# One rounded 256-column product per chunk of tokens for a pair's selection and its gates

### What does this kernel compute?

```python
def grouped_moe(x, router_w, router_bias, w_gate_up, w_down):
    t = x.reshape(-1, D)
    scores = jax.nn.sigmoid((t @ router_w).astype(jnp.float32))
    ...  # top 2 of 16 experts, both in the best group: top_idx
    sel = jnp.take_along_axis(scores, top_idx, -1)
    weights = sel / jnp.sum(sel, -1, keepdims=True)
    gates = jnp.sum(jax.nn.one_hot(top_idx, N_EXPERTS, dtype=jnp.float32) * weights[..., None], 1)
    h = jnp.einsum('td,edf->tef', t, w_gate_up)
    a = jax.nn.silu(h[..., :D_EXPERT]) * h[..., D_EXPERT:] * gates[..., None].astype(h.dtype)
    y = jnp.einsum('tef,efd->td', a, w_down)
    return y.reshape(B, S, D)
```

### Which lines change?

The constant tile `pick` holds three blocks of 128 columns. The middle one is the identity; the outer two begin with 16 columns of the rounded gates (`gate_hi`) and 16 of what the rounding left (`gate_lo`), one outer block for each chunk. One rounded (fp32r) product per chunk, of 256 columns, multiplies the chunk's selection by the identity and by its gates at once, without summing over the chunks. ScalarE then adds the four parts of each slot's gate (two chunks, high and low) with an accumulating copy, and copies `of_slot` from the bank's middle. VectorE fills `pick` with three copies once, and splits the gates with four small steps per layer.

```diff
--- before.py
+++ after.py
@@ -232,6 +232,10 @@
         rw = sb("rw", [P, DK * NE + 16])
         small = sb("small", [P, 512])
         overflow = sb("overflow", [P, 1], I32)
+
+        pick = sb("pick", [P, 3 * P], F32R)
+        picked = [pick[:, 0:2 * P], pick[:, P:3 * P]]
+        gate_hi, gate_lo = ([pick[:, o + n:o + n + NE] for o in (0, 2 * P)] for n in (0, NE))
 
         with ExitStack() as turn:
             proj = turn.enter_context(nc.sbuf_tensor("sb_proj", [P, NC, IN2], F32))
@@ -340,7 +344,7 @@
         slot_of = take(32).rearrange("p (c e) -> p c e", c=NC)
         ss2, rms2, ss_raw1, ss_raw2 = take(2), take(2), take(4), take(4)
         rden = take(16)
-        slot_gates = take(PAIRS)
+        slot_gates, gate_parts = take(PAIRS), take(4)
 
 
         bank = [ctx.enter_context(nc.psum_tensor(f"bank{i}", [P, 512], F32)) for i in range(8)]
@@ -1207,7 +1211,7 @@
                                     i.then_inc(F[done[e]].sem, 1)
 
                 def pair_slots(p):
-                    to = [in_slot[:, ch, 2 * p:2 * p + 2, :].rearrange("p e n -> p (e n)").bitcast(F32) for ch in range(NC)]
+                    to = [in_slot[:, ch, 2 * p:2 * p + 2, :].rearrange("p e n -> p (e n)") for ch in range(NC)]
                     if p == 0:
                         wait(F, "gates", l, 1)
                         wait(F, "in_slot", l, 4)
@@ -1216,9 +1220,7 @@
                     elif p <= 3:
                         wait(F, "xg_d", l, 5 + 2 * p)
                     for ch in range(NC):
-                        nc.tensor.transpose(bank[5][:, ch * P:ch * P + P], to[ch], ident)
-                    for ch in range(NC):
-                        i = nc.tensor.matmul(bank[5][:, T:T + 2], to[ch], gates[:, ch, 2 * p:2 * p + 2], start=ch == 0, stop=ch == 1)
+                        i = nc.tensor.matmul(bank[5][:, ch * T:ch * T + T], to[ch], picked[ch], start=True, stop=True)
                     i.then_inc(F["slot"].sem, 1)
 
                 def late_gather(k):
@@ -1778,8 +1780,9 @@
                         nc.scalar.activation(pair_sg, bank[4][:, 0:FE], ACT.Silu).then_inc(F["sg"].sem, 1)
                         wait(F, "slot", l, p + 1)
                         for e, r in enumerate((slice(0, CAP), slice(CAP, P))):
-                            nc.scalar.activation(slot_gates[r, p:p + 1], bank[5][r, T + e:T + e + 1], ACT.Copy)
-                        nc.scalar.activation(of_slot[p], bank[5][:, 0:T], ACT.Copy).then_inc(F["of_slot"].sem, 1)
+                            parts = bank[5][r, :].rearrange("p (c n e) -> p c n e", c=4, e=NE)[:, 0::3, 0:2, 2 * p + e]
+                            nc.scalar.activation(gate_parts[r, :].rearrange("p (c n) -> p c n", c=NC), parts, ACT.Copy, accum_out=slot_gates[r, p:p + 1])
+                        nc.scalar.activation(of_slot[p], bank[5][:, P:3 * P], ACT.Copy).then_inc(F["of_slot"].sem, 1)
                         for nh in range(2) if p else ():
                             if p == PAIRS - 1:
                                 following(1, (nh,))
@@ -2039,6 +2042,9 @@
                 if l == DEPTH - 1:
                     layer_columns(0, VECTORS2, cur2, 7 * DEPTH).then_inc(G["cur"].sem, 1)
                 dve.wait_ge(set_up.sem, 1)
+                if l == 0:
+                    for n in range(3):
+                        nc.vector.tensor_copy(pick[:, n * P:n * P + P], ident)
                 ts(nsink[:, 0:12].rearrange("p (c h) -> p c h", c=NC), sinks[:, bass.ds(l, 1), :].to_broadcast([P, NC, SWH]),
                    -1.0, None, ALU.mult).then_inc(F["cur"].sem, 1)
 
@@ -2250,7 +2256,13 @@
                 step(tt(gates, scores, hot, ALU.mult))
                 step(nc.vector.tensor_reduce(gsum, gates, axis=AX.X, op=ALU.add))
                 step(nc.vector.reciprocal(grec, gsum))
-                tt(gates, gates, grec.unsqueeze(2).to_broadcast([P, NC, 16]), ALU.mult).then_inc(F["gates"].sem, 1)
+                step(tt(gates, gates, grec.unsqueeze(2).to_broadcast([P, NC, 16]), ALU.mult))
+                for ch in range(NC):
+                    nc.vector.tensor_copy(gate_hi[ch], gates[:, ch, :])
+                dve.drain()
+                for ch in range(NC):
+                    i = tt(gate_lo[ch], gates[:, ch, :], gate_hi[ch].bitcast(F32), ALU.subtract)
+                i.then_inc(F["gates"].sem, 1)
                 slots(1, 0)
                 slots(1, 1)
                 dve.drain()
```

### What does the profiler show before the change?

How to read it: one execution, slowest core, us unless ns; L and a number is a source line. 1 busy time by engine, 2 the same in 40 slices (tenths; PEclk the granted TensorE clock), 3 DMA queues, 4 the chain that set the end, 5 groups by cost and what they waited for, 6 DMA issues and landing times.

```text
span 1562.9 us, 20467 instructions
## 1 busy us (share of the span) xinstructions
PE 1532.9 (98%) x7540; PEld 1172.9 (75%) x7540; DVE 834.0 (53%) x1115; ACT 705.7 (45%) x1147; POOL 89.0 (6%) x159
## 2 busy tenths in 40 slices
PE   8999999999999999999999999999999999999998
PEld 7876444877544688888888888888888888888886
DVE  4665215576421755555667555555555556755554
ACT  5662112583212544445474544454444546554443
POOL 2420000050000000001000000000000020000000
PEclk9999999999999999999999999999999999999999
DMA  7536997455699655656435655546555652655551
GB/s 245 205 122 258 410 415 276 164 172 205 277 416 416 221 189 188 190 187 214 143 129 178 206 188 188 188 136 214 188 188 188 209 175 95 215 188 186 187 190 56
DMA packets 165986, 328.31 MB, mean 210 GB/s; under 512 B 8874, under 2 KB 106896, under 8 KB 152992
## 3 DMA queue, kind: packets, MB, share of 16 engines
q1 hardware_dynamic: 164992, 323.52, 59.6%
q0 software_dynamic: 928, 3.89, 0.8%
HBM read 326.33 MB, written 1.05 MB: 209 GB/s over the span
## 4 chain that ended last, share of the span: by engine, by line
PE 91%; DMA 3%; DVE 2%; ACT 2%; issue 1%; DVEq 0%; POOL 0%; SPq 0%; POOLq 0%; ACTq 0%
PE bank L440 23%; PE bank L442 23%; PE bank L441 23%; PE bank L1204 6%; PE bank L1252 3%; DMA sb_xT<-exp_w_down 2%; PE bank L839 1%; PE bank L1164 1%; DMA sb_raw<-w_in 1%; PE bank L1165 1%; PE bank L868 1%; PE bank L1260 1%; PE bank L1261 1%; PE bank L916 1%; ACT sb_whi L429 1%
## 5 line engine op out<-in xcount | busy, mean ns | idle before, releaser
L436 DVE TENSOR_TENSOR sb_wlo<-sb_raw,sb_whi 128x1024 fp32r<-128x1024 f32 (+2 forms) x419 | 483.2, 1196 | 341.7 <-ACT sb_whi L429 338.0
L429 ACT ACTIVATE sb_whi<-sb_raw 128x1024 fp32r<-128x1024 f32 (+2 forms) x419 | 408.0, 1027 | 316.5 <-PE bank L442 304.2
L440 PE MATMUL bank<-sb_whi,sb_op_hi 128*128 128x512 f32 (+2 forms) x1216 | 475.4, 391 | 6.7 <-DVE sb_op_lo L1994 3.5
L442 PE MATMUL bank<-sb_whi,sb_op_lo 128*128 128x512 f32 (+2 forms) x1216 | 467.9, 385 | 0.0
L441 PE MATMUL bank<-sb_wlo,sb_op_hi 128*128 128x512 f32 (+2 forms) x1216 | 467.0, 384 | 0.0
L440 PEld LDWEIGHTS bank<-sb_whi,sb_op_hi 128*128 128x128 f32 x1216 | 228.8, 188 | 53.5 <-issue 4.2
L442 PEld LDWEIGHTS bank<-sb_whi,sb_op_lo 128*128 128x128 f32 x1216 | 228.5, 188 | 46.1
L441 PEld LDWEIGHTS bank<-sb_wlo,sb_op_hi 128*128 128x128 f32 x1216 | 229.0, 188 | 42.7
L440 PE MATMUL bank<-sb_whi,sb_lat_hi 128*128 128x512 f32 (+2 forms) x456 | 175.7, 385 | 1.0 <-DVE sb_wlo L436 1.0
L442 PE MATMUL bank<-sb_whi,sb_lat_lo 128*128 128x512 f32 (+2 forms) x456 | 174.5, 383 | 0.0
L441 PE MATMUL bank<-sb_wlo,sb_lat_hi 128*128 128x512 f32 (+2 forms) x456 | 174.4, 382 | 0.0
(11 more groups left out here) (265 smaller groups left out, 1332.8 us busy)
## 6 DMA issues: line engine op xcount, KB each, us to landing
sb_raw<-ffn_w SPq DMA_DIRECT2D x264, 512.0 KB, 4.3
sb_moe<-exp_w_gate_up SPq DMA_DIRECT2D x50, 1024.0 KB, 8.6
sb_raw<-w_in SPq DMA_DIRECT2D x84, 512.0 KB, 4.7
sb_moe<-exp_w_down SPq DMA_DIRECT2D x26, 1024.0 KB, 9.0
sb_raw<-w_out SPq DMA_DIRECT2D x32, 512.0 KB, 4.5
sb_per_block<-exp_w_gate_up SPq DMA_DIRECT2D x8, 1024.0 KB, 8.0
sb_xT<-exp_w_gate_up SPq DMA_DIRECT2D x6, 1024.0 KB, 9.3
sb_xT<-exp_w_down SPq DMA_DIRECT2D x4, 1024.0 KB, 11.4
```

The costliest lines, as they stand in the source:

```text
L429: nc.scalar.activation(h, r, ACT.Copy).then_inc(hi_made.sem, 1)
L436: nc.vector.tensor_tensor(o, r, h.bitcast(F32), ALU.subtract).then_inc(lo_made.sem, 1)
L440: nc.tensor.matmul(ps, hi, wh, start=first, stop=False)
L442: return nc.tensor.matmul(ps, lo, wh, start=False, stop=last)
```

### How long did it take before?

| what | value |
|---|---|
| median of 3 runs | 1566.05 us (1564.83 to 1566.48) |
| the profiled execution's own time | 1564.75 us |
| its span | 1562.9 us |
| granted TensorE clock, mean | 0.998 |
| PE busy | 1532.9 us (98%) |
| DVE busy | 834.0 us (53%) |
| ACT busy | 705.7 us (45%) |
| DMA q1, share of 16 engines | 59.6%, 323.52 MB |
| L1204 matmuls (up projections) | 99.6 us in 400 |
| L1252 matmuls (down projections) | 51.1 us in 208 |

### Faster or slower?

New time over old: 0.9981, so close to no change.

The changed kernel takes 1561.81 us (median of 12 runs, 1561.06 to 1565.06) against 1565.0 us for the kernel before (12 runs beside it): a ratio of 0.9981, 95% interval 0.9974 to 0.9989. It is faster by 3.2 us or 0.19%, and outside the forecast range of 1563.2 to 1567.0 us. The profiled span fell from 1562.9 to 1559.3 us. Of the 3.7 us between the 1565.5 us forecast and the time measured, 1.05 us lie in the start: the forecast went out from the 1566.05 us of three runs, and the median of twelve is 1565.0 us.

What follows compares the result with a forecast made beforehand. TensorE and the expert weight stream were taken to run neck and neck; of TensorE's 5.8 us saving, most would become waiting for the last slab, leaving about 0.5 us less: 1565.5 us, 8 times in 10 between 1563.2 and 1567.0 us.

Steps and rivals of the forecast that it cites:

- TensorE saves about 0.36 us a pair, 5.8 us in all: Expert stage, each pair's selection and gate products: 0.71 us on the chain becomes about 0.35 us, 2.9 us a layer.
- the entry: Start of a pair's two new products on TensorE, after the 64-row products: some 0.1 us within their 0.35 us.
- the first pair: Expert stage: its saving alone can pass, up to 0.36 us a layer, less part for the longer ScalarE step.
- Little of that reaches the end: End of the expert stage: DMA engines are busy throughout, so TensorE waits some 2.6 us longer for the last slab.
- The rival: Expert weight stream: slack taken up by earlier slab release passes the whole 5.8 us, 1560.3 us; faster by over 0.2%: 0.11.
- The side costs: VectorE: three copies at the start, 0.7 us together, mostly hidden; extra steps behind the gates 5 us ahead of use.

### Why was the prediction wrong?

The main cause of the measured outcome: TensorE's products for a pair's selection and gates became 0.28 us shorter at seven pairs of each layer, 3.9 us in all, and most of it passed, because the stream of expert weights ended earlier as well. The expert stage, from its first up product to the last pair's down product, fell from 108.03 and 108.58 us to 106.07 and 106.75 us, 3.8 us in all, and the kernel by 3.2 us. With the new products done twice, which only gives TensorE 0.24 us back at each pair, the kernel took 1564.98 us against 1565.06 us for the kernel before: the whole gain was gone.

- **TensorE saves about 0.36 us a pair, 5.8 us in all.** The mechanism was right, the size too large. The step went from 0.71 to 0.43 us, 0.28 us. The term that was too small is the entry, the time lost when these products follow the 64-row products of the up projection, put at 0.1 us: with the two products done twice one more product cost 0.12 us, as estimated, which leaves 0.43 - 0.24 = 0.19 us for the entry. At the first pair, the only one whose saving was expected to reach the end, nothing was gained, since ScalarE's longer gate copies (0.66 instead of 0.35 us) took it up there. That leaves 14 x 0.28 = 3.9 us.
- **Little of that reaches the end, as TensorE arrives earlier at the last slab and waits some 2.6 us longer for it.** This is the step that failed. The landing was taken as fixed, because the DMA engines showed a busy share of 1.00 and the slab had 13 us of other slabs ahead of it. Both were true, and the landing still moved: from between 107.5 and 108.6 us after the first up product (two traces, four layers) to between 105.8 and 106.7 us (two traces again). TensorE's wait for it, forecast to grow by 2.6 us (seven pairs of 0.36 us are 2.5), went from 0.26 and 0.81 us to 0.18 and 0.86 us. Slabs are asked for when TensorE frees their buffers: in the kernel before, the issuing engine waited 18 times in the first layer's stage for up and down products before it asked for an expert slab, 83.9 us in all. At the old pace some slabs were asked for so late that the stream dipped: 62 us into the first layer's stage it moved 369 GB/s, and 31 us into the second layer's 373 GB/s, where the changed kernel moved 422 and 420 GB/s. Two slower kernels dipped 46 us into it as well.
- **How that was shown.** 1.7 us of TensorE time put back into the second and third pair of the changed kernel made the stream dip to 313 GB/s; the last slab landed at 109.24 and 108.78 us, and the kernel took 1567.39 us. The same 1.7 us put into the sixth and seventh pair left the landing at 105.90 and 106.75 us, and the kernel took 1563.88 us (one run each). The last slab was asked for equally late in both, 94.91 and 94.84 us into the first layer's stage, so that its own request is not what moved the landing. How a dip grows into the whole shift is not shown: from 422 to 369 GB/s over 4 us is 0.5 us of streaming by estimate, and the landing of that layer moved by 2.0 us.
- **There is a wall, and the change came down to it.** With 20 more products of each layer left out, TensorE came to the last slab 3.8 and 2.9 us earlier than in the changed kernel; the slab landed at 105.85 and 107.19 us, no earlier than there, and TensorE waited 3.83 and 4.30 us. The prediction's mechanism exists; the landing that does not move was put about 2 us too late.
- **The rival: an earlier release of slabs lets the whole saving pass, 1560.3 us.** This was the right mechanism, and it was given as the way to the other side, behind a chance of 0.11. With the pair's true 0.28 us it gives 1566.05 - 3.9 = 1562.1 us from the time before that the forecast used, against 1561.81 measured. That this is so close is partly luck: from the 1565.0 us of twelve runs it gives 1561.1 us, as 3.2 of the 3.9 us passed.
- **The side costs** on VectorE were judged rightly: the three copies that fill the constant tile took 0.50 us while TensorE had products to do, and the split gates were ready 4.7 us ahead of their use.

The reading of the busy share is the lesson. The Trainium skill, "Perfetto Trace Analysis", section "Identifying the Most-Contended Engine", says to judge DMA by HBM utilization instead of occupancy, since with 16 DMA engines occupancy misleads. The trace agrees: in two neighbouring windows of the kernel before, shares of 1.04 and 0.96 went with 403 and 369 GB/s, and in the changed kernel a share of 1.02 went with 424 GB/s. The Trainium skill, "DMA: Bandwidth & Descriptors", section "Anatomy of one DMA — SWDGE (gpsimd) path", says that any wait for a semaphore happens on the issuing sequencer, and the DMA engines only consume their queues. It says so of transfers that GpSimd issues. Here SyncE issues them, and the runs behave in the same way: with TensorE's time added early, slabs were asked for 1.7 us later than with it added late, and the stream moved 313 instead of 416 GB/s.

Two things stay open. What sets the wall was not found: with 4 MB less to load in each layer, the changed kernel's slab landed at 104.74 and 106.98 us, in the second layer no earlier than with all its bytes (106.66 us). And in the traces of the two kernels themselves the second layer's landing is 0.6 to 1.1 us later than the first's. No run tried why; the traces have no more than a hint: over the stage's last 12 us the changed kernel's stream moved 383 to 409 GB/s in the first layer and 357 to 393 GB/s in the second, where weights of another tensor (`ffn_w` instead of `w_in`) come in beside the last slabs.

### What carries over to other kernels?

A wait of a fraction of a microsecond behind a long DMA does not prove that the transfer's end is fixed: where buffers are freed by the engine that waits, follow the issue of each slab back to its release, and look at GB/s in windows of a few microseconds for dips. In this kernel the places where the next transfer was asked for just in time moved the end of the whole stream, so time saved ahead of them counted; time saved behind them may only turn into a wait.

### What was not expected of the hardware?

A longer wait of TensorE cost twice. With 20 products a layer left out of the changed kernel, TensorE waited 3.83 us for the last slab; its granted clock was then 0.52 over 3 us, near the lower of its two levels (1.2 GHz), and 16 products took 5.05 us instead of 3.65 us. In the second layer they took 5.11 us. These 2.9 us are most of the 3.5 us by which the kernel with fewer products was slower.

The two-column float32 products of a pair, one per chunk, were dear for their size: the trace has four matmuls for the two, and they took 0.34 us on the chain, not far below the 0.43 us of the two rounded products of 256 columns that do their work and the transposes' together.
